# A decoder trunk on one core: gates before two weight splits, and four halves of the output projection interleaved

## The diff under test

On ScalarE the copies of the small products and the sigmoid stand ahead of two weight splits. TensorE no longer waits for the gates before the compression products; a later wait for them, ahead of their use, stays. In the output projection the first four halves, (0, 0), (0, 1), (1, 0) and (1, 1), are computed side by side: all four over blocks 0 to 5, then all four over block 6, then all four over block 7. The halves of b = 1 go to `pair[3]` instead of `pair[1]`. The other twelve halves follow as before.

```diff
+def pair_of(i, k):
+
+    return 3 if i % 3 == 1 and k == 1 else k % 2
...
             pe.wait_ge(cmp_in, 16 * 2 * (l + 1))
             pe.wait_ge(padded, l + 1)
-            s_("gates")
             v_("kn")
...
             e.wait_ge(m["small_ready"], l + 1)
-            for at in (m["z_tile"](9) + 1, m["z_tile"](9) + 2):
-                m["split_hi"](e, l * TILES + at, at)
             e.activation(m["small"][:, 0:128], bank(0)[:, 0:128], ACT.Copy)
             e.activation(m["small"][0:B, 128:160], bank(0)[0:B, 128:160], ACT.Copy)
             e.drain()
             e.activation(m["gate"][:, :].rearrange("p (t n) -> p t n", t=5),
                          m["small"][:, :].rearrange("p (t n) -> p t n", t=5)[:, :, 0:28], ACT.Sigmoid).then_inc(*S_.step("gates"))
+            for at in (m["z_tile"](9) + 1, m["z_tile"](9) + 2):
+                m["split_hi"](e, l * TILES + at, at)
...
                 i = 3 * l + 1
-                for b, a in order_of(i):
+
+                def out_product(b, a, ks):
+                    return product(pe, pair[pair_of(i, b)][:, a, 0:HALF], AT_OUT + b, columns(merged_hi, a),
+                                   columns(merged_lo, a), [(k, k) for k in ks], ks[0] == 0, ks[-1] == KD - 1)
+
+                pe.wait_ge(x_done, 16 * (i + 1))
+                for ks in (range(KD - 2), (KD - 2,), (KD - 1,)):
+                    for b, a in order_of(i)[:4]:
+                        if (b, a) == (0, 0):
+                            pe.wait_ge(merged_done, 8 * l + ks[-1] + 1)
+                        if a == 0:
+                            pe.wait_ge(w_split, l * TILES + AT_OUT + b + 3)
+                        mm = out_product(b, a, ks)
+                        if ks[-1] == KD - 1:
+                            mm.then_inc(proj_ready, 1)
+                for b, a in order_of(i)[4:]:
                     if a == 0:
                         pe.wait_ge(w_split, l * TILES + AT_OUT + b + 3)
-                    pe.wait_ge(x_done, nth(i, b - 2, a) if b >= 2 else 16 * (i + 1))
+                    pe.wait_ge(x_done, nth(i, b - 2, a))
                     for k in range(KD):
-                        if b == 0 and a == 0:
-                            pe.wait_ge(merged_done, 8 * l + k + 1)
-                        mm = product(pe, pair[b % 2][:, a, 0:HALF], AT_OUT + b, columns(merged_hi, a),
-                                     columns(merged_lo, a), [(k, k)], k == 0, k == KD - 1)
+                        mm = out_product(b, a, (k,))
...
-                dve.scalar_tensor_tensor(xk, pair[k % 2][:, a, 0:HALF], scale, xk, ALU.mult, ALU.add).then_inc(x_done, 1)
+                dve.scalar_tensor_tensor(xk, pair[pair_of(i, k)][:, a, 0:HALF], scale, xk, ALU.mult, ALU.add).then_inc(x_done, 1)
```

## The program it belongs to

```python
x = x + 0.5 * swiglu(rms_norm(x, ffn1_norm), ...)
z = rms_norm(x, mix_norm) @ w_in              # queries, keys, values, gates, ...
gates = sigmoid(a_g)                          # 24 of the columns of z
hid = sum over 32 rows r of (ch + pe) @ w1[r] # compression of keys and values
...                                           # attention, DeltaNet, HGRN2
merged = sum(mg[:, :, i] * (branches[i] @ wb[i]) for i in range(3))
x = x + merged @ w_out                        # the output projection
x = x + 0.5 * swiglu(rms_norm(x, ffn2_norm), ...)
```

## The kernel as it stood

| what | value |
|---|---|
| time, median of 3 runs | 3089.06 us (3080.03 to 3092.0) |
| the profiled execution | 3092.99 us |
| its span | 3091.2 us |
| mean granted clock of TensorE | 0.976 |
| TensorE busy | 2945.8 us, 95% |
| weight load busy (PEld, overlaps PE) | 2492.8 us, 81% |
| VectorE, ScalarE, GpSimd busy | 1123.9, 1120.3, 1128.1 us, 36% each |
| DMA | 283.36 MB, mean 92 GB/s |

### Profiler output for the unedited kernel

One profiled execution on the slowest core, in us unless ns is written; L12 is line 12 of the kernel. 1 busy time (PEld: TensorE's weight loads), 2 busy tenths in 40 slices (PEclk: granted clock), 3 DMA queues, 4 the chain that ended last, 5 costly groups with the idle time before them and its releaser, 6 DMA issues.

```text
span 3091.2 us, 68823 instructions
## 1 busy us (share of the span) xinstructions
PE 2945.8 (95%) x28868; PEld 2492.8 (81%) x28868; DVE 1123.9 (36%) x2372; ACT 1120.3 (36%) x1961; POOL 1128.1 (36%) x663
## 2 busy tenths in 40 slices
PE   7999989989989999999999999999999899999998
PEld 6888878658868888888888887776588788888887
DVE  4222341744373335222232224237344732442210
ACT  4333232544333234333243323325523432343422
POOL 3334430434223343444433443314242233433444
PEclk9999997999999999999999999979999999999999
DMA  4333340101122232333333333301001322323233
GB/s 162 128 131 97 102 154 17 56 14 37 68 90 101 85 127 83 98 104 93 105 114 123 126 99 99 142 30 49 21 29 69 116 83 89 127 86 98 95 103 117
DMA packets 83997, 283.36 MB, mean 92 GB/s; under 512 B 13378, under 2 KB 22466, under 8 KB 81346
## 3 DMA queue, kind: packets, MB, share of 16 engines
q1 hardware_dynamic: 82066, 273.21, 27.1%
q10 hardware_dynamic: 1712, 6.94, 0.6%
HBM read 265.01 MB, written 15.09 MB: 91 GB/s over the span
## 4 chain that ended last, share of the span: by engine, by line
issue 55%; POOL 22%; PE 17%; DVE 2%; ACT 2%; POOLq 1%; DMA 0%; DVEq 0%; ACTq 0%; SPq 0%
POOL w_lo L2247 22%; PE pair L2298 5%; PE pair L410 2%; PE pair L421 1%; PE pair L447 1%; PE pair L300 1%; PE pair L396 1%; PE pair L1080 1%; DVE arena L1451 1%; PE pair L356 1%; PE pair L1082 1%; DVE arena L1548 0%; PE pair L332 0%; PE pair L1070 0%; ACT arena L1286 0%
## 5 line engine op out<-in xcount | busy, mean ns | idle before, releaser
L2247 POOL TENSOR_TENSOR w_lo<-raw,w_hi 128x1024 f16<-128x1024 f32 x451 | 992.5, 2211 | 1704.2 <-ACT w_hi L2243 1686.6
L2271 PE MATMUL pair<-h_hi,w_hi 128*128 128x260 f16 x4064 | 1116.2, 275 | 3.3 <-ACT mixed L485 1.9
L2271 PE MATMUL pair<-h_lo,w_hi 128*128 128x260 f16 x4064 | 1115.5, 274 | 0.0
L2271 PE MATMUL pair<-h_hi,w_lo 128*128 128x260 f16 x4064 | 1115.4, 274 | 0.0
L2271 PE MATMUL pair<-arena,w_hi 128*128 128x260 f16 x4096 | 689.7, 275 | 8.4 <-DVE arena L2872 8.4
L2243 ACT ACTIVATE w_hi<-raw 128x1024 f16<-128x1024 f32 x452 | 463.9, 1051 | 350.1 <-PE pair L2271 208.8
L2271 PE MATMUL pair<-arena,w_lo 128*128 128x260 f16 x2048 | 563.6, 275 | 0.0
L2271 PEld LDWEIGHTS pair<-h_hi,w_hi 128*128 128x128 f16 x4064 | 398.6, 98 | 80.1 <-issue 25.4
L2271 PEld LDWEIGHTS pair<-arena,w_hi 128*128 128x128 f16 x4096 | 402.1, 98 | 64.3 <-DVE arena L2872 9.5
L2271 PEld LDWEIGHTS pair<-h_hi,w_lo 128*128 128x128 f16 x4064 | 398.2, 98 | 54.1
L2271 PEld LDWEIGHTS pair<-h_lo,w_hi 128*128 128x128 f16 x4064 | 398.3, 98 | 53.2
(11 more groups left out here) (446 smaller groups left out, 3173.4 us busy)
## 6 DMA issues: line engine op xcount, KB each, us to landing
raw<-in_w_up SPq DMA_DIRECT2D x180, 512.0 KB, 3.5
raw<-in_w_z SPq DMA_DIRECT2D x84, 512.0 KB, 3.5
raw<-in_w_dn SPq DMA_DIRECT2D x64, 512.0 KB, 3.6
raw<-in_w_mg SPq DMA_DIRECT2D x48, 512.0 KB, 3.6
raw<-in_w_dn SPq DMA_DIRECT2D x32, 384.0 KB, 3.2
raw<-in_w_wb SPq DMA_DIRECT2D x24, 512.0 KB, 3.5
raw<-in_w_out SPq DMA_DIRECT2D x16, 512.0 KB, 3.4
arena<-in_slc_pages SPq DMA_DIRECT2D x32, 128.0 KB, 3.2
```

The source lines that it names most:

```text
L2247: e.tensor_tensor(w_lo[s % 4], raw[s % 2], w_hi[s % 4], ALU.subtract).then_inc(w_split, 1)
L2271: mm = pe.matmul(out, w[s % 4][:, kw, :], xx(kx), start=(first and i == 0 and p == 0), stop=(last and i == len(ks) - 1 and p == 2))
```

## Forecast, written ahead of the run

TensorE, busy 95% of the span, was taken to set the pace; 16.7 us at the gates plus 9.3 us in the projection made 26 us off 3089, so 3063 us, 8 times in 10 between 3051 and 3078.

## Measured

The kernel now needs 1.0% less time.

The changed kernel took 3056.28 us (median of 5 runs, 3055.26 to 3064.88) against 3091.72 us of the kernel before (median of 5 runs, 3080.03 to 3094.19): a ratio of 0.9899, 95% interval 0.9883 to 0.9916, so 26 to 36 us less, 31 by the ratio itself. The two medians lie 35 us apart, but the five runs of the kernel before spread over 14 us. The profiled executions span 3091.2 us before and 3053.4 us after, 37.8 us apart. The lines moved by 4 to 16: L300 of before is L304, L2271 is L2275, L2837 is L2853, L2872 is L2888.

A forecast was written before the change was run, and what follows sets the result against it.

The forecast's parts named there:

- 3.8 us behind the gates: Matmul time lost to low clock after TensorE's wait for the gates: 1.8 and 2.0 us in the two layers.
- 4.9 us in the projections: Matmul time lost at clock 0.50 after the output projection's waits for the low part: 2.45 us per layer.
- The gates: Ahead of the compression products: removing the wait gives 12.9 us of waiting plus 3.8 us of clock, 16.7 us.
- moved both splits back by 2 us: ScalarE's two weight splits move back about 2 us, into a stretch where ScalarE is idle.
- The strongest way to the other side: Late splits stall input products, late VectorE the projection, 2 us each per layer; removed waits reappear at VectorE: 3097 us.
- The projection: Output projection, waits for the low part's last two blocks: 13.3 us to gain, 9.3 us after the deduction.
- the 72 products of four halves: In the output projection, six blocks of four halves give about 8 us of ready work, outlasting VectorE's 4 us of splitting.
- the 2 us per layer taken off: In the output projection, VectorE starts some 2 us late and its sums hold the norm, leaving 9.3 us.
- 8.4 + 4.9 = 13.3 us: In the output projection over both layers: 8.4 us in four waits plus 4.9 us of low clock, before the deduction.

## Afterwards

### Why the prediction was right, and some 5 us short

The main cause: TensorE, which is busy 95% of the span, idled at two places in each layer and ran at half clock for a few microseconds behind each, and the change fills both. The places are the wait for the gates and the wait for the last two blocks of the projection's input. From the first product for the gates to the first compression sum a layer took 20.8 and 20.6 us and takes 12.3 us; from VectorE's last merge product to the next norm's first reciprocal, around the output projection, it took 48.7 and 48.5 us and takes 41.8 us. That is 16.9 + 13.6 = 30.5 us, where the prediction had 26. The ratio of the times, 0.9899, is 31 us (26 to 36 by its interval); the medians of five runs each, 3091.72 and 3056.28, lie 35 us apart, but 25 later runs of the kernel before have a median of 3087.25 us, 31 us above the changed kernel. The profiled executions lie 37.8 us apart; of the remaining 7.3 us, 5.9 lie in attention and the recurrences between the two places and 1.4 ahead of the first.

Waits and clock: the waits of before add up to 12.9 us for the gates and 8.4 us for the low part, 21.3 us, so some 9.2 us of the 30.5 are matmuls that no longer run at half speed; TensorE's busy time in the four stretches fell from 117.4 to 107.4 us for the same work. With every wait kept and products whose results nobody reads put ahead of them the granted clock stayed at 1.00 and the four stretches became 8.7 us shorter (ratio 0.9973, interval 0.9961 to 0.9984). The prediction had counted 3.8 us behind the gates and 4.9 us in the projections, 8.7 us, from windows at 0.50 and 0.61. With the clock held the compression products were 3.8 us faster in the two layers and the projections 5.5 us; that the total comes out at 8.7 us as well is in part luck, since the gates came 0.6 us later in all in that run. The Trainium skill, "TensorE: Matmul & The Clock Gate", section Terms, puts the penalty of a throttled stretch at its length times the share of the clock withheld; by that rule half clock costs half its length. The runs agree roughly: 4.9 us at a clock of 0.50 behind the second projection's waits would cost 2.45 us, and holding the clock there gave 2.6 us.

The gates: said to give 16.7 us, measured 16.9 us. Nothing else held the compression products; with this half alone the kernel took 3068.82 us against 3087.25 us, ratio 0.9944. The deferred splits stalled nobody: TensorE's waits in the 40 us behind the stretch, 0.8 and 1.6 us, are those of before. The prediction moved both splits back by 2 us; in the first layer only the first of them starts later (5.2 instead of 3.3 us behind the first product for the gates), and the second waits for the fetch of its weights either way (6.7 and 6.8 us). The order of ScalarE's work, which the change describes first, isn't what brought it: with only the wait removed and the splits still ahead of the gates the stretch took the same 12.3 us, and ScalarE was done 2.67 us before TensorE's first sum. The strongest way to the other side, deferred splits stalling the next input products, didn't happen.

The projection: the 72 products of four halves were said to outlast VectorE's splitting, and did: TensorE idled 0.3 us in the whole stretch instead of 4.2 us. The step that failed is the 2 us per layer taken off because VectorE starts late and its "round for two halves takes 5.3 us with only 0.31 us of waiting left in it". The first finished half did come 2.1 us later (9.7 instead of 7.6 us behind the last merge product), but TensorE paced the round in a second, hidden place: five rounds, 26.6 us, were the time of their matmuls, with TensorE busy throughout (26.50 of 26.50 us). In the kernel before VectorE also waited 0.97 us for ScalarE's square, and ScalarE was late because its weight split waited 0.77 us for TensorE's half. The two engines' timelines of before, at one round of the second layer (start, duration, instruction, idle before it):

```profile
2691.22 1.06 ACT L2243 ACTIVATE w_hi<-raw 128x1024 f16<-128x1024 f32 x1 [0.77 <-PE pair L2271]
2692.19 0.40 ACT L2608 ACTIVATE arena<-x 128x260 f32<-128x260 f32 x1
```

```profile
2692.62 2.15 DVE L2843 TENSOR_TENSOR arena<-arena 128x260 f32<-128x260 f32 x1 [0.97 <-ACT arena L2608]
```

With four halves ready the split doesn't wait, and the square comes sooner; the same two instructions of after, in VectorE's first round:

```profile
2653.54 1.04 ACT L2247 ACTIVATE w_hi<-raw 128x1024 f16<-128x1024 f32 x1
2654.68 0.42 ACT L2624 ACTIVATE arena<-x 128x260 f32<-128x260 f32 x1
```

The round takes 4.44 us, 0.9 us less: 0.5 us less waiting for the square (0.97 to 0.48 us), 0.2 us less waiting for TensorE's half (0.31 to 0.13 us between the instructions) and 0.2 us in a shorter add of squares (2.15 to 1.94 us). Six such rounds win 5.3 us, and VectorE has caught up with TensorE at its 15th add of 16. It was no wide margin: it waits 0.60 us there, and at no add before. With the projection half alone the two stretches take 41.8 us, 13.6 us less in all, which is the whole 8.4 + 4.9 = 13.3 us of the prediction before its deduction. So the term taken off was 4 us, and what VectorE took back was the 0.7 us that TensorE waits for its add in the two projections; the sum without the term is 30.0 us, and 30.5 us were measured at the places of the change.

What stays open: whether anything beyond the 30.5 us was gained. By the ratio there is next to nothing left, by the two medians 5 us. Between the two places, where nothing was changed, a layer took anything between 667.7 and 680.0 us in the profiles of the kernel before, the changed one, either half alone and the one with only the wait removed, in no order that follows the change. How much of this scatter the change moves on average the runs don't tell; the two halves alone give 0.9944 and 0.9968, 27 us together, and both 31 us by the ratio 0.9899 of 3087.25, within their intervals.

### What to carry to other kernels

Where TensorE is the bound, price an idle stretch of it as its length plus the slower matmuls behind it, read from windows of the granted clock; here that was 21.3 us of waits and 9 us of clock over two layers. Take a wait off by asking who needs the result: the compression products never read the gates, and removing that wait shortened their stretch to the same 12.3 us without reordering ScalarE. The slack of an engine's round isn't the last wait in it: follow the other waits back too, since a wait for a neighbour that itself waits for the bound engine is slack as well.

### What the runs showed of the hardware

Two idle stretches of 2.18 and 2.03 us, with three matmuls between them, were followed by 4.9 us at a granted clock of 0.50, that is at 1.2 instead of 2.4 GHz; with matmuls in their place the clock stayed at 1.00. The low stretch isn't always that long: in the kernel with only the gates' wait removed the same two idle stretches ahead of the first projection were followed by 4.83 us at a mean of 0.67. In parts of the kernel that no edit touched the clock differs between the profiled executions: 0.95 to 0.97 over a layer's mixer, with 629 to 640 us of busy time for the same 6869 records, which is about as much as the whole projection half gave.

VectorE's add of squares took 0.43 us, and 1.94 us when GpSimd's subtraction of 2.13 us started 0.48 us ahead of it: it began at 2655.13 and ended at 2657.07, 0.29 us after GpSimd's end at 2656.78:

```profile
2654.65 2.13 POOL L2251 TENSOR_TENSOR w_lo<-raw,w_hi 128x1024 f16<-128x1024 f32 x1 [6.19 <-ACT w_hi L2247]
```

The Trainium skill, "SBUF — State Buffer", section "SBUF: two separate sides", describes the port pair that the two share as an exclusive lock held for the whole instruction; the trace agrees, the add of 0.43 us ending only after GpSimd's instruction did, though the 0.29 us are less than the add takes alone, and no run here took GpSimd's subtraction away.
